# Work ahead of the recurrence reordered: key norms inside the projection, four gate blocks dealt out, first modulation requested at once

### Which function is being tuned?

```python
def _ada(x, c, w, b, g):
    mod = jax.nn.silu(c) @ w + b                       # w is 1024 x 3072: the "modulation"
    shift, scale, gate = jnp.split(mod, 3, axis=-1)
    h = _rms(x, g) * (1 + scale[:, None, :]) + shift[:, None, :]
    return h, gate[:, None, :]

def _rwkv7_branch(zr, mu, ...):
    zr = zr + (_shift(zr) - zr) * mu
    r, k, v, wd, ad, gd = jnp.split(zr, RWKV_SPLITS, axis=-1)
    decay = jnp.exp(-jnp.exp(-jax.nn.softplus(-(w0 + jnp.tanh(wd) @ w2)) - 0.5))
    a = jax.nn.sigmoid(a0 + ad @ a2)
    g = jax.nn.sigmoid(gd) @ g2
    if vres is not None:                               # second layer only
        v = v + (v_first - v) * jax.nn.sigmoid(v0 + vd @ v2)
    kk = hd(k * k_scale)
    kk = kk / jnp.maximum(jnp.sqrt(jnp.sum(kk * kk, axis=-1, keepdims=True)), 1e-12)
    kh = hd(k * (1 + (a - 1) * k_a))
    o = _wkv7_scan(rh, hd(decay), kh, vh, kk, hd(a))   # the recurrence
    ...
    bonus = jnp.sum(rh * kh * r_k, axis=-1, keepdims=True) * vh
    return (groupnorm(o) + bonus) * g @ proj, v

for l in range(2):
    h, gate = _ada(x, c, ada_w[l, 0], ada_b[l, 0], norm_g[l, 0])
    z = h @ w_cat
    # z feeds pooling, a 31-tap depthwise convolution module, _rwkv7_branch
    # and three sigmoid gates g_p, g_c, g_r
    merged = g_p * y_pool + g_c * y_conv + g_r * y_rwkv
    x = x + gate * (merged @ w_o[l])
    h, gate = _ada(x, c, ada_w[l, 1], ada_b[l, 1], norm_g[l, 1])
    x = x + gate * (swiglu(h) if l == 0 else top2_of_8_experts(h))
return _rms(x, final_norm_g)
```

### Which lines change?

The first modulation's sixteen pieces for shift and scale are requested at once, into buffers that are unused at that time (no longer the weight ring, so the first weights no longer wait for them), with x and the first constants ahead; the other constants follow the first weights. TensorE multiplies six of the pieces itself (`lead_rows`), VectorE ten. Of the later ada steps, twelve (second layer: eight) are done while the pc blocks run, four between the z blocks, and the rest in the recurrence, in both layers by one plan; the same holds for the taps: twelve during the z blocks, eighteen in the recurrence. The squares and sums of the key norms run inside the projection, block by block behind z blocks 8 to 11, and the reciprocal stands at the head of the low-rank stretch. The four gate blocks are dealt out: one ahead of the low-rank blocks, one behind "g", one behind the bonus sums, one behind the pooling product. "vres" comes ahead of "a", "g" behind the decay sums.

```diff
-TAPS = [(CONV_K - 1) * b // NB_RKV for b in range(NB_RKV + 1)]
-ADA_Z = 1
-TAPS0 = 1
-BACK_TAPS = ((4, 8, 6, 0, 0, 0), (0, 0, 0, 0, 0, 0))
-BACK_ADA = ((0, 0, 2, 5, 5, 4), (2, 5, 5, 4, 4, 4))
+ADA_PC, ADA_Z = (12, 8), (0, 2, 4, 6)
+BACK_TAPS = (4, 8, 6, 0, 0, 0)
+BACK_ADA = (0, 0, 2, 5, 5, 4)
...
-ADA_LEAD = 12
+ADA_LEAD, LEAD_PE = 16, 6
+LEAD_DMAS = ((6, 2), (0, 2), (8, 1), (2, 2), (9, 1), (10, 1), (4, 2), (11, 1), (12, 1), (13, 1), (14, 1), (15, 1))
...
-            order = run("pc", 0, 6) + run("z", 0, NB_RKV + 1 + l) + run("a", 0, 4) + run("g", 0, 4)
-            order += run("vres", 0, 4 * l) + run("gate_r", 0, 4)
+            order = run("pc", 0, 6) + run("z", 0, NB_RKV + 1 + l) + run("gate_r", 0, 1)
+            order += run("vres", 0, 4 * l) + run("a", 0, 4) + run("g", 0, 4) + run("gate_r", 1, 3)
...
+        def lead_at(n, count=1):
+
+            tile, first = (scr, n) if n < 12 else (rkv_t, n - 12) if n < 15 else (merged_t, 0)
+            return tile[:, 1024 * first:1024 * (first + count)]
+
+        def lead_landed(n):
+
+            return lead_full[[n in range(a, a + count) for a, count in LEAD_DMAS].index(True)], 16
...
-            sp.dma_start(cst[:, :], consts).then_inc(cst_in, 16)
-
-            for i in range(ADA_LEAD // 4):
-                rows, c0 = 4 * P * (i % 2), 1024 * (i // 2)
-                sp.dma_start(v3(ring, 4096 * i, 4, 1024), ada_w[0, 0, rows:rows + 4 * P, c0:c0 + 1024]
-                             .rearrange("(k p) c -> p k c", p=P)).then_inc(lead_full[i], 16)
+            sp.dma_start(cst[:, 0:C_BONES], consts[:, 0:C_BONES]).then_inc(cst_in, 16)
+
+            for i, (n, count) in enumerate(LEAD_DMAS):
+                rows, c0 = P * (n % KC), 1024 * (n // KC)
+                sp.dma_start(lead_at(n, count).rearrange("p (k c) -> p k c", c=1024),
+                             ada_w[0, 0, rows:rows + count * P, c0:c0 + 1024].rearrange("(k p) c -> p k c", p=P)
+                             ).then_inc(lead_full[i], 16)
+                if i == 0:
+                    sp.dma_start(tokm, x_in.rearrange("(t p) d -> p t d", p=P)).then_inc(x_in_tok, 16)
...
-                    if n < 3:
-                        sp.wait_ge(lead_used, 4 * (n + 1))
                     if AFTER[n] is not None:
                         sp.wait_ge(*AFTER[n])
                     for off, src in dmas:
                         k, w = src.shape[1], src.shape[2]
                         sp.dma_start(fill_at(n, w, off, k), src).then_inc(ring_full[s], 16)
+                    if n == 1:
+                        sp.dma_start(cst[:, C_BONES:], consts[:, C_BONES:]).then_inc(cst_more, 16)
...
+            pool.wait_ge(lead_used, ADA_LEAD - LEAD_PE - 3)
...
+            pool.wait_ge(f_ytok, 2)
+            for n in range(ADA_PC[1] + 3):
+                ada_chunk(3, n)
             pooling(1)
-            for n in range(3):
-                ada_chunk(3, n)
-            levels(1, 3, 3, 3 * KC)
+            levels(1, 3, ADA_PC[1] + 3, 3 * KC)
...
+                    square_x(0)
+                    root(rstd[:, :])
+                    act.wait_ge(mod_row_ps, 1)
+                    act.activation(v_first[0:1, :], ps_t[0:1, 5 * 512:7 * 512], ACT.Identity).then_inc(mod_row, 1)
+                    shifted(0, hT, h_ready)
                     act.wait_ge(pads_ready, 1)
+                else:
+                    norm_in(2 * l)
...
+                    if 8 <= b < 12:
+                        act.wait_ge(kk_ready, 4 * l + b - 7)
+                        act.activation(e1[:, b - 8, :], kk_a[:, b - 8, :], ACT.Square).then_inc(kksq_ready, 1)
...
+                gate(l, "gate_r", 0)
                 act.wait_ge(sigt_ps, l + 1)
                 act.activation(scr[:, 6144:7168], ps_t[:, 5 * 512:7 * 512], ACT.Sigmoid).then_inc(sigt_ready, 1)
+                for b in range(4 * l):
+                    evac((l, "vres", b), bon[:, b, :], ACT.Sigmoid, bias=pcol(l, "v0", b))
...
-                for b in range(4 * l):
-                    evac((l, "vres", b), bon[:, b, :], ACT.Sigmoid, bias=pcol(l, "v0", b))
-                act.wait_ge(kk_ready, 4 * (l + 1))
-                act.activation(e1[:, :, :], kk_a[:, :, :], ACT.Square).then_inc(kksq_ready, 1)
...
-                for b in range(KC // 2):
-                    gate(l, "gate_r", b)
+                gate(l, "gate_r", 1)
+                gate(l, "gate_r", 2)
...
-                    if l == 0 and b < NB_RKV:
-                        ada_steps(2 if b < 4 else ADA_Z)
+                    if l == 0 and b in ADA_Z:
+                        ada_steps(1)
                     if b < NB_RKV:
-                        conv_taps(l, *((1 + TAPS[b], 1 + TAPS[b + 1]) if l else (1 + TAPS0 * b, 1 + TAPS0 * (b + 1))))
+                        conv_taps(l, 1 + b, 2 + b)
+                    if b == NB_RKV - 1:
+                        v = rkv_t[:, 8 * SEQ:12 * SEQ]
+                        if l == 0:
+                            link(dve.tensor_copy(v_first[:, :], v))
+                        else:
+                            link(dve.tensor_tensor(v_first[:, :], v_first[:, :], v, ALU.subtract))
+                    if 9 <= b < 13:
+                        dve.tensor_scalar(inv4[:, b - 9, :], take(), 1e-24, None, ALU.max).then_inc(zd_free, 1)
...
             def rwkv_inputs(l):
-                dve.wait_ge(za_done, ACT_DONE[l, "a", 3])
+                dve.wait_ge(zd_free, zd[0])
+                inverse(inv4_t, None)
                 for b in range(4):
+                    dve.wait_ge(za_done, ACT_DONE[l, "a", b])
                     link(dve.tensor_scalar(tmp[:, :], a_b[:, b, :], 1.0, pcol(l, "ka", b), ALU.subtract, ALU.mult))
                     dve.wait_ge(kk_ready, 4 * (l + 1))
                     link(dve.scalar_tensor_tensor(out=kkv[:, b, :], in0=tmp[:, :], scalar=1.0, in1=kkv[:, b, :],
                                                   op0=ALU.add, op1=ALU.mult))
                 for b in range(4):
-                    link(dve.scalar_tensor_tensor(out=e2[:, b, :], in0=rr[:, b, :], scalar=pcol(l, "rk", b),
-                                                  in1=kkv[:, b, :], op0=ALU.mult, op1=ALU.mult))
-                dve.tensor_copy(tmp[:, 0:1], e2[:, 3, 0:1]).then_inc(rkk_ready, 1)
-                if l == 0:
-                    link(dve.tensor_copy(v_first[:, :], rkv_t[:, 8 * SEQ:12 * SEQ]))
-                else:
+                    ins = dve.scalar_tensor_tensor(out=e2[:, b, :], in0=rr[:, b, :], scalar=pcol(l, "rk", b),
+                                                   in1=kkv[:, b, :], op0=ALU.mult, op1=ALU.mult)
+                ins.then_inc(rkk_ready, 1)
+                dve.wait_ge(rkk_ready, l + 1)
+                if l > 0:
                     dve.wait_ge(za_done, ACT_DONE[l, "vres", 3])
                     v1 = rkv_t[:, 8 * SEQ:12 * SEQ]
-                    link(dve.tensor_tensor(v_first[:, :], v_first[:, :], v1, ALU.subtract))
                     link(dve.tensor_tensor(v_first[:, :], v_first[:, :], scr[:, 5120:6144], ALU.mult))
                     link(dve.tensor_tensor(v1, v1, v_first[:, :], ALU.add))
-                for b in range(4):
-                    dve.tensor_scalar(inv4[:, b, :], take(), 1e-24, None, ALU.max).then_inc(zd_free, 1)
-                dve.wait_ge(zd_free, zd[0])
-                inverse(inv4_t, None)
-                for b in range(4):
-                    dve.tensor_tensor(bon[:, b, :], take(), vv[:, b, :], ALU.mult).then_inc(zd_free, 1)
                 dve.wait_ge(rstd_ready, roots[0])
                 link(dve.tensor_tensor(kk_a, kk_a, inv4, ALU.mult))
...
+                    dve.tensor_tensor(bon[:, b, :], take(), vv[:, b, :], ALU.mult).then_inc(zd_free, 1)
...
+                ada_steps(ADA_PC[l])
...
-            link(dve.tensor_tensor(c_silu[:, :], c_sig[:, :], par[:, P_C:P_C + KC], ALU.mult))
+            dve.tensor_tensor(c_silu[:, :], c_sig[:, :], par[:, P_C:P_C + KC], ALU.mult).then_inc(c_silu_ready, 1)
+            dve.wait_ge(c_silu_ready, 1)
+            ada_steps(1)
...
-            ada_steps(2)
+            ada_steps(3)
             norm_root(0)
-            ada_steps(2 * KC - 2)
+            ada_steps(KC - 2)
...
+            def lead_rows(first, last):
+
+                for n in range(first, last):
+                    pe.wait_ge(*lead_landed(n))
+                    for h in range(2):
+                        ins = mm(bank(5 + h, 512, 0, 1), c_silu[:, n:n + 1], lead_at(n)[:, 512 * h:512 * h + 512],
+                                 n == 0, n == LEAD_PE - 1)
+                return ins
+
+            def lead_sums():
+
+                pe.wait_ge(mod_row, 1)
+                pe.wait_ge(lead_used, KC - LEAD_PE)
+                for c in range(KC):
+                    mm(bank(7, 24)[:, c:c + 1], v_first[0:1, P * c:P * c + P], cc(C_ONES, 1, 0, 1), True, False)
+                    mm(bank(7, 24)[:, c:c + 1], ada_acc[:, P * c:P * c + P], cc(C_ONES, 1), False, True)
+                pe.wait_ge(lead_used, ADA_LEAD - LEAD_PE)
```

(91 more changed lines are left out.)

### What did one profiled run look like?

One profiled execution on the slowest core, in us unless ns is written; L12 is line 12 of the kernel. 1 busy time (PEld: TensorE's weight loads), 2 busy tenths in 40 slices (PEclk: granted clock), 3 DMA queues, 4 the chain that ended last, 5 costly groups with the idle time before them and its releaser, 6 DMA issues.

```text
span 2027.6 us, 29297 instructions
## 1 busy us (share of the span) xinstructions
PE 1857.9 (92%) x11534; PEld 1547.0 (76%) x11534; DVE 1458.3 (72%) x1427; ACT 955.2 (47%) x819; POOL 103.5 (5%) x151
## 2 busy tenths in 40 slices
PE   2978979879998989899599999999999999999997
PEld 1857878758887868788478888888888888878886
DVE  5376654665552855533599998999989999899996
ACT  1113121044432131210367777777767777667774
POOL 0130110200001002200000000000000000000000
PEclk7888999989998979989799999999999999999999
DMA  9461251885523515512399999899999999899993
GB/s 341 159 241 43 88 206 44 275 275 184 184 82 113 186 49 184 200 43 83 126 331 365 373 369 341 314 374 366 374 331 334 360 372 372 309 326 361 374 372 130
DMA packets 220521, 504.57 MB, mean 249 GB/s; under 512 B 9808, under 2 KB 36560, under 8 KB 220320
## 3 DMA queue, kind: packets, MB, share of 16 engines
q1 hardware_dynamic: 207680, 458.56, 62.6%
q0 software_dynamic: 12768, 44.96, 6.6%
HBM read 502.43 MB, written 1.05 MB: 248 GB/s over the span
## 4 chain that ended last, share of the span: by engine, by line
PE 77%; DVE 12%; DMA 5%; issue 3%; ACT 2%; POOL 0%; DVEq 0%; SPq 0%; ACTq 0%; POOLq 0%
PE ps L1622 23%; PE ps L2001 17%; PE ps L2003 17%; PE ps L2002 17%; DMA wide<-in_ada_w 4%; DVE wide L998 2%; DVE w_lo L1335 2%; DVE conv_y L1132 2%; PE ps L2017 1%; ACT w_hi L818 1%; DVE scr L973 1%; PE ps L2180 1%; DVE rkv L1069 0%; DVE tmp L1068 0%; DMA cst<-in_consts 0%
## 5 line engine op out<-in xcount | busy, mean ns | idle before, releaser
L1335 DVE TENSOR_TENSOR w_lo<-ring,w_hi 128x2048 fp32r<-128x2048 f32 x369 | 839.8, 2290 | 145.4 <-ACT w_hi L818 145.0
L818 ACT ACTIVATE w_hi<-ring 128x2048 fp32r<-128x2048 f32 x369 | 707.6, 1919 | 327.0 <-PE ps L2003 324.2
L2001 PE MATMUL ps<-w_hi,f_hi 128*128 128x512 f32 x1072 | 427.1, 398 | 12.4 <-DVE f_lo L1438 7.4
L2003 PE MATMUL ps<-w_hi,f_lo 128*128 128x512 f32 x1072 | 420.2, 392 | 0.0
L2002 PE MATMUL ps<-w_lo,f_hi 128*128 128x512 f32 x1072 | 419.6, 391 | 0.0
L1622 PE MATMUL ps<-h,ring 128*128 128x256 f32 x1392 | 320.5, 389 | 12.3 <-ACT h L682 5.6
L1622 PEld LDWEIGHTS ps<-h,ring 128*128 128x128 f32 x1392 | 266.4, 193 | 54.7 <-issue 9.8
L2001 PEld LDWEIGHTS ps<-w_hi,f_hi 128*128 128x128 f32 x1072 | 202.7, 189 | 55.0 <-issue 12.7
L2003 PEld LDWEIGHTS ps<-w_hi,f_lo 128*128 128x128 f32 x1072 | 202.4, 189 | 43.9
L2002 PEld LDWEIGHTS ps<-w_lo,f_hi 128*128 128x128 f32 x1072 | 203.0, 189 | 40.6
L2001 PE MATMUL ps<-w_hi,act_hi 128*128 128x512 f32 x536 | 214.4, 400 | 8.7 <-DVE act_lo L1351 7.9
(11 more groups left out here) (288 smaller groups left out, 1506.8 us busy)
## 6 DMA issues: line engine op xcount, KB each, us to landing
ring<-in_moe_w SPq DMA_DIRECT2D x336, 1024.0 KB, 7.2
wide<-in_ada_w POOLq DMA_DIRECT2D x84, 512.0 KB, 5.0
ring<-in_w_in SPq DMA_DIRECT2D x20, 2048.0 KB, 9.1
ring<-in_ffn_w SPq DMA_DIRECT2D x66, 512.0 KB, 4.6
ring<-in_w_o SPq DMA_DIRECT2D x4, 2048.0 KB, 10.8
ring<-in_ada_w SPq DMA_DIRECT2D x3, 2048.0 KB, 21.5
ring<-in_rwkv_proj SPq DMA_DIRECT2D x2, 2048.0 KB, 7.9
ring<-in_w_in SPq DMA_DIRECT2D x2, 1024.0 KB, 8.0
```

Of the source, the lines that this page charges most:

```text
L818: act.activation(w_hi[:, slot % N_SPLIT, :], pieces[:, slot, :], ACT.Identity).then_inc(hi_ready, 1)
L1335: dve.tensor_tensor(w_lo[:, slot % N_SPLIT, :], pieces[:, slot, :], w_hi[:, slot % N_SPLIT, :].bitcast(f32), ALU.subtract).then_inc(split_ ...
L2001: pe.matmul(dst, lh, rh, start=first, stop=False, skip_group_check=True)
L2003: return pe.matmul(dst, ll, rh, start=False, stop=last, skip_group_check=True)
```

### What were the times without the change?

| | before |
|---|---|
| median of 3 runs | 2024.14 us (2021.12 to 2025.80) |
| profiled execution, own time / span | 2029.42 / 2027.6 us |
| busy PE / PEld / DVE / ACT / POOL | 92% / 76% / 72% / 47% / 5% |
| mean granted TensorE clock | 0.952 |
| chain that ended last | PE 77%, DVE 12%, DMA 5%, issue 3%, ACT 2% |
| DMA | 504.57 MB, mean 249 GB/s |

### What did the forecast say?

Three stretches on the path change; FFN and experts, some 1,400 us bound by TensorE, stay. Opening 13 + first projection 10 + low-rank 11 + 9 - taps 3 = 40 us, so 2024 becomes 1984 us, range 1970 to 2000.

### What happened to the run time?

The kernel now needs 0.86% less time.

The changed kernel takes 2007.66 us (median of 4 runs, 2006.11 to 2012.23) where the kernel before took 2024.54 us in the same comparison: a ratio of 0.9914, 95% interval 0.9896 to 0.9931. It is 17 us faster; 40 had been forecast, and 2007.66 lies above the range of 1970 to 2000 us. The profiled execution took 2012.23 us, its span is 2010.2 us (before 2029.42 and 2027.6); it is the longest of the four, 4.6 us above their median.

What follows compares the result with a forecast made beforehand.

Steps and rivals of the forecast that it cites:

- Opening: Before TensorE's first projection: six products to TensorE, all sixteen pieces requested at once; start near 44 us instead of 57.27, 13 us off.
- by the projection's rate: Opening: TensorE's rows cost twelve products of 512 columns at about 0.86 us each, or 10 us.
- the sums come before the last pieces are in: Opening: the row sums, 6.96 us behind VectorE's products before, would be done before the last modulation pieces arrive.
- Projection of the first layer: First projection's start to low-rank inputs: nineteen blocks of 3.6 us, 68 us, plus norms and waits; 73 instead of 83 us.
- some waits: First layer's projection: waits for pieces, counted with four norm products between the blocks' 68 us and the expected 73 us.
- moved into idle time: First layer's projection: twelve of VectorE's modulation steps, which slow the blocks, move into its idle time ahead of them.
- Projection of the second layer: Second layer's projection: no gain or loss forecast; its 320 instructions in 71.85 us served as pace for the first layer.
- Low-rank stretches: Low-rank inputs to recurrence: norms done, gate blocks in the waits; 45 and 47 us become 34 and 38, 11 and 9 off.
- Taps and ada steps in the second recurrence: Second layer's recurrence: convolution taps moving in cost more than the modulation steps that leave; 3 us slower.
- The rest: FFN and expert stages behind the three changed stretches: some 1,400 us bound by TensorE, staying as they are.

### Why was the prediction wrong?

The direction was right (forecast: faster), the size was not: 17 us of 40.

**The main cause of what was measured.** The gain is that of three parts which lean on each other: an opening that lets the first projection start 16.6 us earlier, and low-rank stretches (from the low-rank inputs to the recurrence) that are 7.4 and 8.2 us shorter, by an early reciprocal and by gate blocks that fill TensorE's waits. Each was shown by taking it back alone: without the new opening the kernel takes 11.5 us more (ratio to the kernel before 0.9971 instead of 0.9914), without the early norms 8.7 us more (0.9957), without the dealt gate blocks 23 us more (1.0029). The three add up to 43 us, more than the 17 of the whole change, so they are not parts of a sum; without the dealt blocks nothing of the change is left.

**The main cause of the miss.** The projections, for which 10 us of gain in the first layer and none in the second were forecast, became 2.7 and 5.9 us longer: 18.6 of the 22.6 us by which the forecast was off. Two waits make up most of it: TensorE's for the squares of the key norms, in both layers, and VectorE's for modulation pieces, in the first. With the norm sums one block later and the small weight DMAs behind the modulation pieces, the first projection takes 75.1 us instead of 86.2, the second 74.9 instead of 79.4, 15.6 us in all, and the kernel 1993.8 us (0.9838). That lies in the forecast range, but it is another kernel's time.

Point by point:

- *Opening, forecast 13 us.* The start was put at 44 us and came at 40.7. One half of the mechanism held: with all pieces requested at once and six of the sixteen products on TensorE, VectorE's last ada step ends at 31.3 us, where it had ended at 48.5. The twelve products took 11.4 us; the forecast had 10, at 0.86 us each "by the projection's rate", which by its own rows is 0.90. The other half, that "the sums come before the last pieces are in", did not hold: eight of sixteen columns need the last piece, only 2.2 of the 10.0 us of sums lie ahead of VectorE's last step's end, and VectorE waits 7.8 us for the sums behind its last step, more than the 7.1 it had waited. These are its last step before:

```profile
47.26 1.28 DVE L998 SCALAR_TENSOR_TENSOR wide<-wide,c_silu 128x1024 f32<-128x1024 f32 x1 [4.66 <-DMA wide<-in_ada_w]
```

  and, in the changed kernel, its last step and what follows it:

```profile
30.01 1.28 DVE L1020 SCALAR_TENSOR_TENSOR wide<-merged,c_silu,wide 128x1024 f32<-128x1024 f32 x1
39.13 0.17 DVE L1039 TENSOR_TENSOR mods<-ps,par 128x16 f32<-128x16 f32 x1 [7.84 <-PE ps L1651]
```

  So the start came earlier than forecast though one of its two reasons failed. Not foreseen was that about 4.7 us of it are given back in the projection.
- *Projection of the first layer, forecast 73 us, measured 86.2.* This is the step that failed. It counted the work of the blocks (19 of 3.6 us), four sums and "some waits", and took the place of the sums as harmless. TensorE's period rose from 3.45 to 4.99 us for four blocks: 0.44 us is the sum, 1.10 the wait for its input, as the sum stands in TensorE's order one block ahead of where that can be ready. The waits make 4.4 us a layer. And the twelve ada steps were called moved into idle time. VectorE was idle there, but the pieces were not in: by GpSimd's order behind ten small DMAs, and by transfers of 7 to 8 us each. VectorE came out of them at 77.3 us, 9.5 us after the first z block was there to be mixed. With the ten small DMAs behind the pieces it came out at 71.4, and the projection took 80.5 us. Both edits together took 11.1 us off the 86.2; the 2.1 us between 75.1 and the forecast's 73 were not traced.
- *VectorE behind that.* GpSimd's pooling then falls on the first mixes, and slows them, as it had slowed others in the kernel before:

```profile
80.24 0.71 POOL L612 TENSOR_TENSOR sg<-sg,pool_u 64x256 f32<-64x256 f32 x1
80.35 0.89 DVE L1090 TENSOR_TENSOR tmp<-raw 128x256 f32<-128x256 f32 x1
81.03 1.15 POOL L606 TENSOR_TENSOR pool_b<-pool_a 128x538 f32<-128x538 f32 x1
81.28 1.19 DVE L1091 SCALAR_TENSOR_TENSOR rkv<-tmp,par,raw 128x256 f32<-128x256 f32 x1
```

  These two operations take 0.42 and 0.48 us when GpSimd is quiet (at 93.89 and 94.35 us of the same trace). The Trainium skill, page "SBUF — State Buffer", section "SBUF: two separate sides", says that an operation of VectorE with two SBUF inputs and one of GpSimd that reads SBUF take one pair of ports by turns, the later waiting for the whole of the other; the durations here, 0.89 and 1.19 us, agree with that. In the trace of the kernel before the same pair took 0.83 us each beside GpSimd's pooling, at 109.61 and 110.48 us, and the forecast gave it no term of its own. No run has it taken away, so its price is open. The run with the small DMAs moved has the same slow mixes 6 us earlier, so they are not what the two edits removed.
- *Projection of the second layer, forecast unchanged, measured 5.9 us longer.* The forecast put nothing for the sums in this layer. The four waits are 4.4 us and the four sums themselves 1.7, together all of it: with the sums one block later it took 74.1 us, with the norms taken back out of it 72.4.
- *Low-rank stretches, forecast 34 and 38 us, measured 37.5 and 38.7.* The mechanism held, and the second was nearly right. What the forecast did not see is that their length is not fixed by their instructions; in one profiled execution each of five kernels, with the same instructions in them, they took 33.6, 35.0, 37.3, 37.5 and 38.1 us in the first layer at granted clocks of 0.90, 0.85, 0.82, 0.77 and 0.78, and 38.7, 39.5, 39.6, 42.2 and 42.5 us in the second at 0.87, 0.83, 0.83, 0.76 and 0.76. TensorE waits here for other engines, its clock falls to half and comes back at different points. The Trainium skill, "TensorE: Matmul & The Clock Gate", section "What's actually happening", puts it as "the default state is throttled, and activity releases the throttle"; the rows agree in part: in the run with the sums one block later the clock stood at 0.50 behind a wait of 3.5 us and at 1.00 after TensorE had been busy, but in the changed kernel it stayed at 1.00 behind the same wait. The forecast had no term for the clock here, and gave its 34 and 38 us without a sum.
- *Taps and ada steps in the second recurrence, forecast +3 us, measured +2.7.* Right as to size, but the six variants, with the same code there, have 210.8 to 216.0 us against 209.2 before, so the match is partly luck.
- *The rest, forecast unchanged, measured 3.3 us longer.* The forecast put the feed-forward and the experts at some 1,400 us; they take 227.7 and 1059.8. The experts' stage has the same instructions. In the kernel before and the six variants it took 1057.7 to 1063.1 us from the same code, with mean granted clocks of 0.97 and 0.98. The 3.3 us are in this scatter; no cause for them was tried.

### What carries over to other kernels?

When work is moved into a stage bound by an engine that runs in order, look up when its input can be ready by the order of the engine that makes it, and put it one unit behind that point; the edit of one index was worth 7.7 us here, more than the 3.5 us that all eight sums add to TensorE's work (0.44 us each, once they wait for nothing). "Idle time" of an engine is free for work only if the data are there: follow the transfers of that work back to the queue that issues them and to what else that queue issues first. Filling an engine's waits with independent blocks can be worth more than their duration, and parts of one reordering should be tried one by one, since their gains do not add.

### What did the runs show of the hardware beyond the forecast?

- With the clock of TensorE at half in places, the same low-rank stretch took from 33.6 to 38.1 us (first layer, mean granted clock 0.90 to 0.78) and 38.7 to 42.5 us (second, 0.87 to 0.76). Behind a wait of 3.5 us the clock fell to half in one execution (714.30 to 719.30 us of the run with the sums one block later) and stayed at full in another. A few microseconds saved ahead of such a stretch may not arrive behind it.
- A piece of 512 KB requested by GpSimd took 8.42 us (59.33 to 67.75) and 7.21 us in the projection beside the weight fills; the median of all such pieces of the execution is 4.9 us from issue to landing.
- Products with one column are not free, with one partition of weights no more than with 128: the four instructions of a column of the first modulation, two of each kind, took about 0.62 us of TensorE's time at full clock and 1.03 us at half (29.06 to 31.54, and 31.54 to 35.09 us).
